# An even number of expert blocks, the last two down splits moved to free weight tiles, and the final stage inside the loop's program

### Which function is being tuned?

```python
def routed_experts(h, top_e, top_w, w_gate, w_up, w_down):
    ...
    padded = (counts + MOE_BLOCK - 1) // MOE_BLOCK * MOE_BLOCK      # MOE_BLOCK = 128
    ...
    def expert_block(args):
        tok, e = args
        xb = h_pad[tok]
        hid = jax.nn.silu(xb @ w_gate[e]) * (xb @ w_up[e])
        return hid @ w_down[e]

    yb = lax.map(expert_block, (row_tok.reshape(n_blocks, MOE_BLOCK), block_e))
    yb = yb.reshape(rows, d) * row_w[:, None].astype(yb.dtype)
    return jax.ops.segment_sum(yb, row_tok, num_segments=t + 1)[:t]
...
        hp = layer_norm(DEEPNORM_ALPHA * hp + f[:n_prompt].reshape(hp.shape), ln2_g[i], ln2_b[i])
        hs = layer_norm(DEEPNORM_ALPHA * hs + f[n_prompt:].reshape(hs.shape), ln2_g[i], ln2_b[i])
```

### What was edited?

The threshold that rounds the number of blocks moves by one, so that the walk has an even number of blocks. The last two blocks leave the loop's body: their down splits go to `up_h` and `up_l` of parity 0, one into each half, and their down products to two different PSUM tiles, `p_tr` and `p_dn`. The final stage no longer has a program of its own. Its instructions follow in the expert stage's program, the sums are read into the space of the raw weights, all nine tiles of `acc[0]` first and all nine of `acc[1]` after them, and each of these waits only for the scatters of its own parity and for the buffers to be free.

```diff
-            link(pool.iota(even_i[:, :], pattern=[[2, 64]], base=1, channel_multiplier=0))
+            link(pool.iota(even_i[:, :], pattern=[[2, 64]], base=0, channel_multiplier=0))
...
+        POOL_ADDS = ()
+        def piece(t):
+            part = raw_up[:, t // 4, t % 4 // 2, 4 * (t % 2):4 * (t % 2) + 4, :]
+            return part.rearrange("p k n -> p (k n)")
+        first_acc = [raw_dn[:, i // 2, i % 2, :] for i in range(2 * DN_SLOTS)] + [piece(t) for t in (9, 10, 11)]
+        total = [piece(t) for t in range(N_TILES)]
+        y_tail = [first_acc[N_TILES - 1], total[N_TILES - 1]]
+        def tail_split(w, k):
+            return w[:, 0, k, :, :].rearrange("p (a k) n -> p a (k n)", a=2)
...
-        HEAD = 5
+        HEAD = 4
...
             early = eng.value_load(rt.tab[0:1, ENDS, N_EXP:N_EXP + 1], min_val=N_EXP - BEFORE, max_val=P - 8 - BEFORE)
             for n in range(HEAD):
                 body(n, n % 2, True)
-            with eng.Fori(HEAD - 1, early + (BEFORE - 2), 2) as b:
-                for u in (1, 2):
+            with eng.Fori(HEAD - 2, early + (BEFORE - 4), 2) as b:
+                for u in (2, 3):
                     body(b + u, u % 2, True)
-            body(early + (BEFORE - 1), 1, False)
-            body(early + BEFORE, 0, False)
-            return early + (BEFORE - 1), early + BEFORE
+            return early + (BEFORE - 2), early + (BEFORE - 1), early + (BEFORE - 3), early + (BEFORE - 4)
...
+            sp.dma_start(lng[:, :], io.ln2_g[0].partition_broadcast(P)).then_inc(s_lng, 16)
+            sp.dma_start(lnb[:, :], io.ln2_b[0].partition_broadcast(P)).then_inc(s_lnb, 16)
+            early = entry(sp, ENDS, N_EXP, P - 8 - BEFORE)
+            second, last = early + (BEFORE - 2), early + (BEFORE - 1)
+            sp.wait_ge(tail_l_done, 2)
+            wait(sp, up_l_done, last + 1)
+            sp.sem_inc(sp_go, 1)
+            wait(sp, added[0], dma_count(second, 0))
+            sp.sem_inc(sp_go, 1)
+            for i in range(N_TILES):
+                sp.dma_start(first_acc[i], io.acc[0][i * P:(i + 1) * P, :]).then_inc(s_x[i], 16)
+            wait(sp, added[1], dma_count(last, 1))
+            sp.sem_inc(sp_go, 1)
+            for i in range(N_TILES):
+                sp.dma_start(total[i], io.acc[1][i * P:(i + 1) * P, :]).then_inc(s_x[i], 16)
...
+            def tail_high(n, k):
+                in0, in1 = arrivals(act, n)
+                slot = entry(act, DOWN, n, DN_SLOTS - 1)
+                wait(act, down_in[0], in0)
+                act.sem_inc(act_go, 1)
+                wait(act, down_in[1], in1)
+                act.sem_inc(act_go, 1)
+                act.activation(tail_split(up_h, k), raw_dn[:, bass.ds(slot, 1), :, :].rearrange("p a k n -> p (a k) n"),
+                               ACT.Copy).then_inc(tail_h_done, 1)
+            def y_tail_out(n, k, src):
+                wait(act, down_done, n + 1)
+                act.activation(y_tail[k].rearrange("p (h n) -> p h n", h=2), src, ACT.Copy).then_inc(y_act, 1)
...
-            hid_high(last, 0)
-            down_high(last, 0)
-            y_out(second, 1)
-            y_out(last, 0)
+            second, last, third, fourth = over_blocks(act, body)
+            silu(second, 0)
+            hid_high(third, 1)
+            tail_high(second, 0)
+            down_high(third, 1)
+            y_out(fourth, 0)
+            tail_high(last, 1)
+            silu(last, 1)
+            hid_high(second, 0)
+            y_out(third, 1)
+            hid_high(last, 1)
+            act.wait_ge(s_eps, 1)
+            act.activation(warm[:, :], eps[:, :], ACT.Sqrt)
+            wait(act, up_l_done, last + 1)
+            act.sem_inc(act_go, 1)
+            y_tail_out(second, 0, p_tr[:, :, :])
+            y_tail_out(last, 1, p_dn[:, :, :])
+            for i in range(N_TILES):
+                act.wait_ge(*summed(i))
+                act.activation(first_acc[i], total[i], ACT.Identity, accum_out=sums[:, i:i + 1]).then_inc(s_mean, 1)
...
+            def tail_index(n, k):
+                pool.tensor_copy(idx_t[:, k:k + 1], rt.idx[:, at(n)]).then_inc(index_t, 1)
+            def scatter_tail(n, par, k):
+                wait(pool, y_act, n + 1)
+                pool.sem_inc(go, 1)
+                wait(pool, added[par], dma_count(n - 2, par))
+                pool.sem_inc(go, 1)
+                pool.indirect_dma_start(out=io.acc[par], in_=y_tail[k], in_offset=None,
+                                        out_offset=bass.IndirectOffsetOnAxis(ap=idx_t[:, k:k + 1], axis=0),
+                                        bounds_check=bound, oob_is_err=False,
+                                        compute_op=ALU.add).then_inc(added[par], 16)
...
-            second, last = over_blocks(pool, body)
-            scatter(second, 1)
-            scatter(last, 0)
-            wait(pool, added[1], dma_count(second, 1))
-            wait(pool, added[0], dma_count(last, 0))
-            wait(pool, gathered[1], dma_count(second + 2, 1))
-            wait(pool, gathered[0], dma_count(last + 2, 0))
+            second, last, third, fourth = over_blocks(pool, body)
+            tail_index(second, 0)
+            tail_index(last, 1)
+            scatter(fourth, 0)
+            scatter(third, 1)
+            pool.wait_ge(index_t, 2)
+            scatter_tail(second, 0, 0)
+            scatter_tail(last, 1, 1)
+            wait(pool, added[0], dma_count(second, 0))
+            wait(pool, added[1], dma_count(last, 1))
...
-            second, last = over_blocks(pe, body)
-            turn_hid(last, 0)
-            down(second, 1)
-            down(last, 0)
+            def down_tail(n, par, k, out):
+                pe.wait_ge(tail_l_done, k + 1)
+                wait(pe, hidl_done, n + 1)
+                for h in range(2):
+                    cols = slice(512 * h, 512 * (h + 1))
+                    terms = [(a[:, par, k2, :], tail_split(w, k)[:, k2, cols]) for k2 in range(2)
+                             for a, w in ((hid_h, up_h), (hid_h, up_l), (hid_l, up_h))]
+                    for i, (a, w) in enumerate(terms):
+                        mm = pe.matmul(out[:, h, :], a, w, start=(i == 0), stop=(i == len(terms) - 1))
+                mm.then_inc(down_done, 1)
+            second, last, third, fourth = over_blocks(pe, body)
+            up(second, 0)
+            turn_hid(third, 1)
+            down(fourth, 0)
+            up(last, 1)
+            turn_hid(second, 0)
+            down(third, 1)
+            turn_hid(last, 1)
+            down_tail(second, 0, 0, p_tr)
+            wait(pe, y_act, second)
+            down_tail(last, 1, 1, p_dn)
...
+            def tail_low(n, k):
+                slot = entry(v, DOWN, n, DN_SLOTS - 1)
+                v.wait_ge(tail_h_done, k + 1)
+                tt(tail_split(up_l, k), raw_dn[:, bass.ds(slot, 1), :, :].rearrange("p a k n -> p (a k) n"),
+                   tail_split(up_h, k).bitcast(F32), ALU.subtract).then_inc(tail_l_done, 1)
             v.memset(xg[:, :, :], 0.0).then_inc(zeroed, 1)
-            _, last = over_blocks(v, body)
-            hid_low(last, 0)
-            down_low(last, 0)
-def final_stage(nc, io, keep):
...
+            second, last, third, _ = over_blocks(v, body)
+            hidden(second, 0)
+            hid_low(third, 1)
+            tail_low(second, 0)
+            down_low(third, 1)
+            hidden(last, 1)
+            hid_low(second, 0)
+            tail_low(last, 1)
+            hid_low(last, 1)
...
             for i in range(N_TILES + 2):
-                if i < N_TILES:
+                if i < N_TILES and i not in POOL_ADDS:
                     v.wait_ge(s_x[i], 32)
-                    v.tensor_tensor(x[:, i, :], x[:, i, :], x2[:, i, :], ALU.add).then_inc(s_sum, 1)
+                    tt(total[i], total[i], first_acc[i], ALU.add).then_inc(s_sum, 1)
                 if i >= 2:
                     affine(i - 2)
...
-        final_stage(nc, io, keep)
```

More of the change, by code:

```diff
@@ L1871, in expert_stage @@
         y = m.sb("y", [P, 2, D])
+        lng, lnb = m.sb("lng", [P, D]), m.sb("lnb", [P, D])
+        sums, neg = m.sb("sums", [P, N_TILES]), m.sb("neg", [P, N_TILES])
+        squares, rs = m.sb("squares", [P, N_TILES]), m.sb("rs", [P, N_TILES])
+        eps, warm = m.sb("eps", [P, 1]), m.sb("warm", [P, 1])
+        idx_t = m.sb("idx_t", [P, 2], I32)
         p_gu = m.ps("p_gu", [P, 2, 512])
@@ L1884, in expert_stage, with summed @@
         go, act_go, sp_go, zeroed = (m.sem(n) for n in ("go", "act_go", "sp_go", "zeroed"))
+        tail_h_done, tail_l_done, index_t = m.sem("tlh"), m.sem("tll"), m.sem("ixt")
+        s_x = [m.sem(f"x{i}") for i in range(N_TILES)]
+        s_lng, s_lnb, s_eps, s_sum, s_sum_pool, s_mean, s_square, s_neg, s_std, s_y, s_out, s_v = (
+            m.sem(n) for n in ("lng", "lnb", "eps", "sum", "sump", "mean", "square", "neg", "std", "y", "out", "vch"))
+        POOL_ADDS = ()
[7 more added lines that the diff above has]
```

(63 more changed lines are left out.)

### Where does the old version spend its time?

One profiled execution on the slowest core, in us unless ns is written; L12 is line 12 of the kernel. 1 busy time (PEld: TensorE's weight loads), 2 busy tenths in 40 slices (PEclk: granted clock), 3 DMA queues, 4 the chain that ended last, 5 costly groups with the idle time before them and its releaser, 6 DMA issues. The chain is left out here.

```text
span 1487.4 us, 24146 instructions
## 1 busy us (share of the span) xinstructions
PE 1274.6 (86%) x6387; PEld 1083.6 (73%) x6387; DVE 1126.9 (76%) x1443; ACT 876.7 (59%) x1043; POOL 783.4 (53%) x643
## 2 busy tenths in 40 slices
PE   4787979995699989759999999999999999999820
PEld 3786879993488867647888877788878778887720
DVE  6925759743769876648999888889889888998718
ACT  8521201205525453148888888888878878888625
POOL 1017765903600036324778666677757666776610
PEclk9898989997799989969999999999999999999955
DMA  9233316256422345156899999999999998999447
GB/s 283 105 91 58 79 25 96 66 30 235 160 104 113 108 163 185 47 214 227 298 372 325 352 357 329 363 312 369 334 328 337 325 361 299 367 339 344 86 138 285
DMA packets 114164, 334.94 MB, mean 225 GB/s; under 512 B 30736, under 2 KB 61456, under 8 KB 89536
## 3 DMA queue, kind: packets, MB, share of 16 engines
q1 hardware_dynamic: 88928, 280.51, 52.7%
q0 software_dynamic: 24752, 53.73, 14.6%
q10 hardware_dynamic: 432, 0.07, 0.0%
HBM read 289.29 MB, written 71.14 MB: 242 GB/s over the span
## 5 line engine op out<-in xcount | busy, mean ns | idle before, releaser
L2154 DVE TENSOR_TENSOR moe_up_l<-rt_raw_up,moe_up_h 128x2048 fp32r<-128x2048 f32 x154 | 352.7, 2292 | 90.1 <-ACT moe_up_h L1971 89.8
L1971 ACT ACTIVATE moe_up_h<-rt_raw_up 128x2048 fp32r x154 | 294.1, 1912 | 108.5 <-DMA rt_raw_up<-in_w_up_dram 76.5
L2062 POOL DMA_INDIRECT acc<-moe_y,moe_idx_s x77 | 240.7, 3126 | 65.5 <-POOL moe_idx_s L2059 42.7
L2093 PE MATMUL moe_p_gu<-moe_up_h,moe_x_h 128*128 128x512 f32 x616 | 245.0, 398 | 2.6 <-DVE moe_x_l L2163 2.0
L2093 PE MATMUL moe_p_gu<-moe_up_l,moe_x_h 128*128 128x512 f32 x616 | 244.4, 397 | 0.0
L2093 PE MATMUL moe_p_gu<-moe_up_h,moe_x_l 128*128 128x512 f32 x616 | 244.4, 397 | 0.0
L2053 POOL DMA_INDIRECT moe_xg<-tok,moe_idx_g x79 | 165.1, 2090 | 63.6 <-POOL moe_idx_g L2050 61.8
L2175 DVE TENSOR_TENSOR moe_dn_l<-rt_raw_dn,moe_dn_h 128x2048 fp32r<-128x2048 f32 x77 | 176.0, 2285 | 14.0 <-ACT moe_dn_h L2017 14.0
L2017 ACT ACTIVATE moe_dn_h<-rt_raw_dn 128x2048 fp32r x77 | 147.8, 1920 | 28.6 <-PE moe_p_dn L2105 14.3
L2059 POOL COPY moe_idx_s<-keep_small 128x1 int32 (+1 forms) x77 | 107.2, 1393 | 106.9 <-ACT moe_y L1994 106.9
L2105 PE MATMUL moe_p_dn<-moe_dn_h,moe_hid_h 128*128 128x512 f32 x308 | 131.0, 425 | 27.3 <-DVE moe_dn_l L2175 27.3
(11 more groups left out here) (426 smaller groups left out, 2689.9 us busy)
## 6 DMA issues: line engine op xcount, KB each, us to landing
rt_raw_up<-in_w_gate_dram SPq DMA_DIRECT2D x64, 1024.0 KB, 9.3
rt_raw_up<-in_w_up_dram SPq DMA_DIRECT2D x64, 1024.0 KB, 19.2
rt_raw_dn<-in_w_down_dram SPq DMA_DIRECT2D x64, 1024.0 KB, 17.1
acc<-proj_ax SPq DMA_DIRECT2D x18, 512.0 KB, 2.6
final_x<-acc SPq DMA_DIRECT2D x18, 512.0 KB, 13.1
co_win<-in_w_in_dram SPq DMA_DIRECT2D x16, 512.0 KB, 4.9
resid<-trunk_x SPq DMA_DIRECT2D x9, 512.0 KB
proj_res<-resid SPq DMA_DIRECT2D x9, 512.0 KB, 3.2
```

What stands on the lines that cost most here:

```text
L1971: act.activation(up_h[:, par, half, :, :], raw_up[:, bass.ds(slot, 1), half, :, :].rearrange("p a k n -> p (a k) n"), ACT.Copy).then_inc(u ...
L2062: pool.indirect_dma_start(out=io.acc[par], in_=y[:, par, :], in_offset=None, out_offset=bass.IndirectOffsetOnAxis(ap=idx_s[:, par:par + 1] ...
L2093: mm = pe.matmul(p_gu[:, par, :].rearrange("p (a n) -> p a n", a=2), x, w, start=(i == 0), stop=(i == len(terms) - 1))
L2154: low = tt(up_l[:, par, half, :, :], raw_up[:, bass.ds(slot, 1), half, :, :].rearrange("p a k n -> p (a k) n"), up_h[:, par, half, :, :].b ...
```

### How fast was the old version?

| what | value |
|---|---|
| time, median of 3 runs (lowest to highest) | 1494.21 us (1489.81 to 1494.61) |
| time of the profiled execution, and its span | 1489.15 us, 1487.4 us |
| share of the span busy: TensorE, VectorE, ScalarE, GpSimd | 86%, 76%, 59%, 53% |
| TensorE busy in 1300 to 1400 us, granted clock | 98.45 us of 100, 1.00 |
| blocks walked over (scatters, L2062) | 77 |
| a down product of 12 matmuls (L2105) at clock 1.00 | 1405.71 to 1408.74 us |
| last down product (L2105) of the span ends | 1428.65 us |
| first load of the final stage is issued (L2217) | 1437.46 us |
| transfers in 1445 to 1465 us | 412 GB/s |
| last VectorE instruction ends | 1483.53 us |

### Faster or slower?

Change in run time: -1.4%.

| kernel, first set of runs | median | lowest to highest | ratio to before, 95% interval |
|---|---|---|---|
| before | 1493.51 us | 1489.81 to 1494.61 us | |
| changed | 1471.17 us | 1467.96 to 1473.42 us | 0.9858, 0.9837 to 0.9879 |

The changed kernel is 22.3 us faster by the medians, 21.2 us by the ratio. Its profiled execution took 1473.42 us, the slowest of its four, with a span of 1471.7 us.

A forecast was written before the change was run, and what follows sets the result against it. TensorE was taken to bound the loop, then a serial tail, then VectorE's normalisation. An earlier first normalisation gave 1494.2 - 21.3 = 1472.9 us; the stated prediction was 1472.5 us, range 1465 to 1481 us.

The forecast's parts named there:

- The last odd scatter: Serial tail after the loop: the last scatter into the odd sum should land near 1414.5 us.
- The 77th block: End of the block walk: its rows are all out of bounds, the true number is 76, an empty block is dropped.
- TensorE would end: Serial tail: three down products of about 2.8 us nearly without gaps, TensorE ending near 1405 instead of 1428.65 us.
- The even sum would be complete: Serial tail: last even scatter lands near 1411 us, and loads of the even sum start at 1411.
- the tail's gain: Final loads: odd tiles come only behind all nine even ones, which gives back part of the earlier start.
- The first odd tile: Final loads: nine even tiles take some 12 us at 412 GB/s, the first odd tile follows near 1426.3 us.
- The share of the empty block: Serial tail: dropping the empty block makes up(75), ending at 1396.5 us, the last gate-and-up product; no separate gain given.
- the forecast's way to slower: Block walk and final loads: 78 blocks add 18.5 us, load order 6 us, giving 1497.4 us; slower by over 0.3%: chance 0.02.
- VectorE's chain: Final stage: from the first normalisation, at 1430.9 us, the VectorE chain and the end are unchanged.
- The 21.3 us of the forecast: Whole gain, at the final stage's start: first normalisation at 1430.9 us against 1452.2 us before.

The follow-up runs named there:

- second set: The unaltered changed kernel run again on one chip beside the follow-up kernels and the kernel before (1494.24 us): 1475.72 us, ratio 0.9865.
- the even walk alone: Kernel before with only the number of blocks changed, 76 instead of 77; final stage, barrier and one down-split buffer stay: 1490.88 us, ratio 0.9968.

### Why was the prediction right, and where its terms were off?

The forecast was 1472.5 us in a range of 1465 to 1481 us, and the kernel took 1471.17 us in the first set and 1475.72 us in the second. Before, it took 1493.51 and 1494.24 us. Times "behind the mark" are counted from the end of the last gate-and-up product of a real block.

The main cause of the gain is that the last two down splits no longer wait for one buffer. With this part alone undone, and the rest of the change in place, the kernel took 1487.86 us instead of 1475.72 us, 12.1 us of the 18.5 us gained on that chip. In that kernel TensorE has two more waits, of 4.5 and 4.8 us, and behind each the down product runs at a granted clock of 0.50 and takes 5.5 us instead of 3.0 us at 1.00. The last odd scatter is then issued 25.4 us behind the mark instead of 11.9 to 12.3 us, it lands 35.8 us behind it instead of by 20.7 us at the latest, and the first odd load waits for that. The late even scatter delays the first even load too (25.0 us behind the mark instead of 14.1 to 14.7 us), about 1.5 us of it by a table load on ScalarE that this kernel alone does there.

Point by point:

- The 77th block is empty, and the walk shrinks to 76. Right: gate-and-up matmuls of one form fell from 616 to 608.
- TensorE would end about 8.5 us behind the last gate-and-up product. Right: 8.85 us, where it was 32.1 us.
- The even sum would be complete, and its loads start, 14.5 us behind the mark. Right: 14.7 and 14.1 us. In the first trace two even scatters, 6.9 and 6.2 us from issue to landing, set this; in the second trace the copy of the down product out of PSUM came last ahead of the second scatter.
- The forecast saw that the tail's gain would not come through whole, since the odd tiles queue behind the even ones. Right, and shown: with both sums loaded tile by tile the kernel took 1468.83 us, 6.9 us less, though its loads began 4.5 us later.
- The first odd tile would be in 29.8 us behind that product. This term was mis-sized: it was used at 32.8 us in the first trace and at 31.2 us in the second. From the first load to the first odd tile the forecast had 15.3 us, and 18.1 and 17.1 us were measured. It took 412 GB/s from the first load on, by which ten tiles take 12.7 us, and 2.6 us more that it did not name; the first 6 us moved 152 and then 303 GB/s, by an estimate from these figures 2.3 us of traffic less than at 412 GB/s. So the first normalisation came 37.2 us behind the mark in the first trace and 35.5 us in the second, not 34.4 us.
- The last odd scatter would land 18 us behind the mark, while the even loads are still running, and hold nothing up. Right for the changed kernel: it had landed when SyncE had issued the last even load, 20.7 us behind the mark. With the one buffer back it was this scatter that held up the odd loads.
- The share of the empty block stood in no term of its own, and in the forecast's way to slower a block was priced at 9.25 us. With the even walk alone the kernel took 1490.88 us, only 3.4 us less than before. TensorE's tail did shrink by 9.1 us, but the last scatter then is a real one, and the barrier waits for its landing: 12.5 us from the last scatter's issue to the first load instead of 6.5 us.
- VectorE's chain from the first normalisation to its last instruction would be unchanged. Right: 31.3 us in both.

The 21.3 us of the forecast, counted between the two traces from the same mark to the end of the span, are 17.8 us; the missing 3.5 us are the first normalisation, 2.8 us later than forecast because of the odd tile, and a slightly longer end (0.7 us). So the closeness of the total is partly luck: the forecast missed the first set's median by 1.3 us, while the part of the program that it spoke of gained 3.5 us less than forecast; the second set's median lies 3.2 us above the forecast. The medians of the first set differ by 22.3 us, and that is not evidence for each term: the mark itself moved between 1398.6 and 1407.4 us in the five traces with 76 blocks (1396.5 us before), with the same work up to there. Whether any of this drift is due to the change stays open.

The Trainium skill's page "DMA: Bandwidth & Descriptors", section "Queues, rings and completion order", says that each DMA engine consumes its descriptors in ring order. By that rule an odd tile issued tenth waits for nine others, and the traces agree: 12.1 us from issue to landing for that tile, and 4.6 us from the first load's issue to the first sum in the kernel whose first pair of tiles stood first.

### What carries over to other kernels?

Where a sum needs two inputs, load them pair by pair: starting one half early helps only if the first result needs nothing from the other half, and here the kernel whose even loads began 4.5 us earlier was 6.9 us slower. In a serial tail, a shared buffer costs twice, its wait and the clock behind it, and tiles that the loop has just finished with are free to take its place. Before counting on the removal of empty work, look for what real latency it covers: taken out alone, 9.1 us of TensorE time were worth 3.4 us.

### What did the runs show of the hardware?

A scatter that adds 128 rows to a sum in DRAM took 6.0 to 6.9 us from issue to landing in the changed kernel, with an instruction of only 1.5 us, so that two in a row into the even sum took 13.8 us from the issue of the first to the landing of the second (1399.41 to 1413.24 us). With nine loads of 512 KB issued beside it one took 10.4 us. And traces of nearly the same program put the same mark up to 11 us apart (1396.5 to 1407.4 us), of which up to 9 us lay ahead of the expert stage (its first gather started at 643.5 to 652.7 us), which is half of the whole effect measured here: only distances from a common mark could be compared.
